# A hybrid encoder layer on eight cores: the place of the feed-forward background step and of the dt matmuls

## The diff under test

The background step of TensorE in the feed-forward blocks is taken from behind the up matmuls of a group and put between the gate and the up matmuls of the next group; the last one stays behind the last group. The other engines' background steps stay where they are. In the input projection the 8 dt matmul groups (TensorE) and their 8 copies (VectorE) go from behind the 16 channels to between z and the channels.

```diff
@@ pe_ffn
             for j in range(nf):
                 fc = fc0 + j
                 for W, pb, name, wk, wb in tiles:
+                    if name == "up" and fc > 0:
+                        bg.step(1)
                     e.wait_ge(*self.w_at(wb, wk, n, h, g))
                     for kc in range(16):
                         if fc == 0:
@@
                 for t2 in range(2):
                     self.bank[t2] = [self.A.at("silu", n, h, fc, t2)]
                     self.bank[2 + t2] = [self.V.at("ht", n, h, fc, t2)]
-                bg.step(1)
+        bg.step(1)
         yield
@@ pe_inproj1
                     n += 1
                     if tb % 2:
                         bg.step(1)
+            e.wait_ge(*self.sig("ld_wdt").at(0))
+            for tb in range(8):
+                b = n % 4
+                e.wait_all(self.bank[b])
+                for kc in range(16):
+                    ins = e.matmul(self.ps[b][:, 0:16], self.xt(ti)[:, kc, tb * 128:(tb + 1) * 128], self.wdt1[:, kc, :],
+                                   kc == 0, kc == 15)
+                ins.then_inc(*self.P.mark("dt", ti, tb))
+                self.bank[b] = [self.V.at("dt", ti, tb)]
+                n += 1
             for g in range(4):
@@
             self.pe_chT(e, ti, 14)
             self.pe_chT(e, ti, 15)
-            e.wait_ge(*self.sig("ld_wdt").at(0))
-            for tb in range(8):
...
@@ dve_inproj1
                     if tb % 2:
                         bg.step(1)
+            for tb in range(8):
+                e.wait_ge(*self.P.at("dt", ti, tb))
+                e.tensor_copy(out=self.dtraw[:, ti * 8 + tb, :], in_=self.ps[self.tokbank(ti, 16 + tb)][:, 0:16]
+                              ).then_inc(*self.V.mark("dt", ti, tb))
             for ch in range(16):
@@
-            for tb in range(8):
-                e.wait_ge(*self.P.at("dt", ti, tb))
...
```

More of the change, by code:

```diff
@@ L1105, in dve_inproj1 @@
                           ).then_inc(*self.V.mark("cv", ti, ch, k))
-            for tb in range(8):
-                e.wait_ge(*self.P.at("dt", ti, tb))
-                e.tensor_copy(out=self.dtraw[:, ti * 8 + tb, :], in_=self.ps[self.tokbank(ti, 16 + tb)][:, 0:16]
-                              ).then_inc(*self.V.mark("dt", ti, tb))
             if ti == 0:
```

## The program it belongs to

```python
h = x
h = h + 0.5 * rms_norm(swiglu(rms_norm(h, ffn1_pre), ffn1_wg, ffn1_wu, ffn1_wd), ffn1_post)   # hidden width 5504
h = h + parallel_mixer(h, ...)     # proj = u @ w_in -> q, k, v, z, xbc, dt; attention and SSD side by side
h = h + memory_xattn(h, mem, ...)
h = h + 0.5 * rms_norm(swiglu(rms_norm(h, ffn2_pre), ffn2_wg, ffn2_wu, ffn2_wd), ffn2_post)

def swiglu(x, wg, wu, wd):
    return (jax.nn.silu(x @ wg) * (x @ wu)) @ wd
# in the mixer:
xbc = jax.nn.silu(causal_dwconv(xbc, conv_w, conv_b))          # 2048 channels, 4 taps
dt = jax.nn.softplus(dt_raw + dt_bias)                          # dt_raw: 16 columns of proj
```

## Baseline

| | |
|---|---|
| time, median of 2 runs | 6342.57 us (6140.77 and 6544.36) |
| the profiled execution, own time | 6137.62 us |
| its span, slowest core (core 0) | 6136.1 us |
| spans of the 8 cores | 6095.0 to 6136.1 us |
| granted TensorE clock, mean of each core | 0.938 to 0.944 |
| TensorE busy | 5390.5 us (88%) |
| VectorE, ScalarE, GpSimd busy | 24%, 22%, 8% |
| chain that ended last: TensorE / DMA / VectorE / ScalarE | 71% / 10% / 10% / 4% |

### Profiler output for the unedited kernel

How to read it: one execution, slowest core, us unless ns; L and a number is a source line. 1 busy time by engine, 2 the same in 40 slices (tenths; PEclk the granted TensorE clock), 3 DMA queues, 4 the chain that set the end, 5 groups by cost and what they waited for, 6 DMA issues and landing times.

```text
span 6136.1 us, 65160 instructions; the slowest of 8 cores (6095.0 to 6136.1 us)
## 1 busy us (share of the span) xinstructions
PE 5390.5 (88%) x25362; PEld 2464.2 (40%) x25362; DVE 1493.2 (24%) x1860; ACT 1371.3 (22%) x2132; POOL 480.9 (8%) x369
## 2 busy tenths in 40 slices
PE   7999999999999679788565588669999998899998
PEld 4444444444444234344222243224444443344444
DVE  3111110210110352444344413762200102210003
ACT  3111001110001132222488623342100001000002
POOL 0000000000000000255100000000000000000000
PEclk7999999999999889899889899679999999999998
DMA  8755697965686976555511178767655967745554
GB/s 172 130 98 86 94 138 112 180 118 78 92 139 110 197 157 122 115 119 130 128 38 35 48 139 184 216 175 140 113 76 70 157 97 141 141 72 83 69 74 128
DMA packets 721325, 722.48 MB, mean 118 GB/s; under 512 B 77432, under 2 KB 626768, under 8 KB 720896
## 3 DMA queue, kind: packets, MB, share of 16 engines
q0 software_dynamic: 499536, 346.67, 41.5%
q1 hardware_dynamic: 220784, 371.32, 21.2%
q10 hardware_dynamic: 704, 0.33, 0.0%
HBM read 910.76 MB, written 154.14 MB: 174 GB/s over the span
## 4 chain that ended last, share of the span: by engine, by line
PE 71%; DMA 10%; DVE 10%; ACT 4%; issue 4%; SPq 0%; POOL 0%; DVEq 0%; ACTq 0%; POOLq 0%
PE ps L102 68%; DVE BIG L120 3%; DMA hT<-stg 2%; ACT BIG L108 2%; DMA stg<-hT 2%; DMA W<-ffn_wd 2%; DVE BIG L130 2%; PE ps L101 2%; DVE XT L130 1%; DVE stg L120 1%; ACT BIG L111 1%; DMA W<-ffn_wu 1%; PE ps L105 1%; DMA W<-w_out 1%; DMA W<-x_tok 1%
## 5 line engine op out<-in xcount | busy, mean ns | idle before, releaser
L102 PE MATMUL ps<-XT,W 128*128 128x512 bf16 x13312 | 3001.6, 387 | 91.2 <-ACT BIG L111 23.6
L102 PEld LDWEIGHTS ps<-XT,W 128*128 128x128 bf16 x13312 | 1322.3, 100 | 1720.8 <-issue 232.2
L102 PE MATMUL ps<-BIG,W 128*128 128x512 bf16 (+1 forms) x6848 | 1514.2, 381 | 8.4 <-DMA W<-ffn_wd 4.1
L102 PEld LDWEIGHTS ps<-BIG,W 128*128 128x128 bf16 x6848 | 672.4, 98 | 807.9 <-issue 30.9
L120 DVE TENSOR_TENSOR BIG<-sg,ps 128x512 bf16<-128x512 f32 x344 | 221.1, 684 | 2171.3 <-PE ps L102 2171.3
L108 ACT ACTIVATE sg<-ps 128x512 f32<-128x512 f32 x344 | 186.7, 595 | 1532.1 <-PE ps L102 1531.9
L108 ACT ACTIVATE BIG<-ps 128x1024 f32<-128x1024 f32 (+3 forms) x417 | 327.7, 822 | 309.8 <-PE ps L102 182.7
L101 PE MATMUL ps<-BIG,cb 128*128 128x512 bf16 (+3 forms) x608 | 154.6, 379 | 191.3 <-ACT BIG L108 190.2
L142 POOL DMA_DIRECT2D W<-ffn_wg x60 | 68.5, 1142 | 2445.0 <-PE ps L102 2431.5
L120 DVE TENSOR_TENSOR BIG<-BIG 128x1024 bf16<-128x1024 f32 (+3 forms) x160 | 170.5, 1066 | 277.5 <-ACT BIG L108 241.1
L111 ACT COPY sg<-ps 128x512 f32<-128x512 f32 x49 | 28.7, 585 | 867.4 <-PE ps L102 867.4
(11 more groups left out here) (123 smaller groups left out, 2625.7 us busy)
## 6 DMA issues: line engine op xcount, KB each, us to landing
stg<-hT SPq DMA_DIRECT2D x224, 512.0 KB, 7.2
W<-ffn_wd POOLq DMA_DIRECT2D x32, 2752.0 KB, 22.0
W<-ffn_wg POOLq DMA_DIRECT2D x52, 1536.0 KB, 15.4
W<-ffn_wu POOLq DMA_DIRECT2D x52, 1536.0 KB, 18.0
hT<-stg SPq DMA_DIRECT2D x112, 512.0 KB, 7.1
W<-w_in POOLq DMA_DIRECT2D x24, 2048.0 KB, 18.1
yraw<-sg SPq DMA_DIRECT2D x96, 256.0 KB, 4.5
stg<-yraw SPq DMA_DIRECT2D x48, 512.0 KB, 8.4
```

Source lines behind the costliest of these rows:

```text
L102: return self.e.matmul(out, lhsT=lhsT, rhs=rhs, start=start, stop=stop)
```

## Measured

| | before | changed |
|---|---|---|
| lowest time of one execution | 6127.68 us | 5988.32 us |
| profiled execution, own time | 6137.62 us | 5999.45 us |
| its span, slowest core | 6136.1 us | 5997.9 us |
| spans of the 8 cores | 6095.0 to 6136.1 us | 5923.8 to 5997.9 us |
| granted clock, mean of each core | 0.938 to 0.944 | 0.947 to 0.955 |

The changed kernel is 2.35% faster, some 144 us by the ratio; the two profiled executions differ by 138 us.

What follows compares the result with a forecast made beforehand. TensorE was taken to bound the kernel where it changes, busy 88% of the span. Savings of 91 (block 4) + 38 (block 1) + 3 (dt) = 132 us off 6140 gave 6008 us, range 5980 to 6065.

Steps and rivals of the forecast that it cites:

- Block 4, forecast 91 us: Last feed-forward block: TensorE no longer idles for the residual, saving 3.92 + 1.76 = 5.7 us a step, 16 times.
- Block 1, forecast 38 us: First feed-forward block: the diagonal matmul's 3.38 us wait shrinks to about half a microsecond, saving 4.7 us, 8 times.
- The feared milder case: First block: a gap of half a microsecond still brings the clock down, kernel at 6025 us; no separate chance given.
- Blocks 2 and 3, forecast nothing: The two blocks between: the background matmuls don't wait there, so nothing moves.
- dt, forecast 3 us net: Input projection: v uses waits behind the last channels, later channels and set-up take most back; net 3 us saved.
- The other two terms: Input projection, first half: v uses some 14 us of waits; dt and the z evictions delay the channels by 6 us.
- The strongest way to the other side: Mid-group steps find inputs late or hold up silu evictions, clock stays down, dt costs 10 us: 6150 us; no separate chance.

## Review

### Why the prediction was right, and where it was thin

The forecast was 6008 us, in a range of 5980 to 6065; the profiled execution took 5999.45 us and the measured ratio is 0.9765. The cause of the gain: in block 4, TensorE's program asked for each residual right behind the up matmuls that VectorE had to digest first, 16 times 3.92 us of idling with a lowered clock behind each; between the next gate and up matmuls the residual is 3 us old, and block 4 went from 700.7 to 608.0 us. The same move took 41.2 us from block 1. With the background step moved alone, and dt left as it was, the kernel already took 0.9754 (0.9703 to 0.9805) of the time before.

- **Block 4, forecast 91 us.** Measured 92.7. It was summed as 3.92 us of wait and 1.76 us of slower matmuls, 16 times. That the second term belongs to the idle time was shown by filling the wait with 18 useless matmuls: the matmuls behind went from 15.66 to 13.98 us, the granted clock from 0.91 to 1.00, the block by 27.0 us. The Trainium skill, page "TensorE: Matmul & The Clock Gate", section "What's actually happening", says that the array's clock is 1.2 or 2.4 GHz according to how busy it has been; the windows of block 4 agree (0.91 with idle stretches, 1.00 with them filled).
- **Block 1, forecast 38 us.** Here the diagonal matmul of every second background item waited 3.38 us. Measured 41.2. The copy out of the bank left 0.51 us of that wait, as forecast; the term was 3 us too small, as 4.7 us an item should have been 5.15. The forecast gave no reason for its 4.7: its own rows, a wait shorter by 2.9 us and matmuls shorter by 2.55 us (30.34 to 27.79), add up to 5.4 an item. The feared milder case, that half a microsecond of idling would still bring the clock down, didn't come: the matmuls behind it took 27.57 us at a granted clock of 1.00 over the block.
- **Blocks 2 and 3, forecast nothing.** Right: block 2's gate and up matmuls took 613.5 us before and 613.3 us changed, block 3's 600.9 us in both.
- **dt, forecast 3 us net.** The first half's waits behind the last channel (6.30 and 4.64 us) went and the set-up in the second half took its share back: its wait grew from 12.43 to 27.85 us, and that half took 3.1 to 4.2 us longer in each of three executions. That last loss was forecast as 5 us, a little too much. The net, 1 to 6 us by the medians of the profiles, rests on a first half that varies by 15 us from execution to execution; no timed comparison resolved it. The other two terms, 14 us gained behind the last channel and 6 us lost by the channels' later start, were not shown one by one, and that 3 us came out near is no proof of them.
- **The strongest way to the other side**, that the step in the middle finds its inputs late or holds up the silu evictions, did not happen in any size at half a group's shift: on the slowest core two residuals of 16 came late, by 5.5 us in all. It is real one half-step further: with the step a full group later in block 4, ScalarE's silu came late and TensorE waited 1.32 us at each gate, 28.0 us for the block.

About 144 us were measured by the ratio (138 by the two profiled executions) and 134 are accounted for by the two blocks. The rest is of the size of dt's few us and of the spread of the other stages between executions; more can't be said from these profiles.

### What to carry to other kernels

Where engines run fixed programs, look at what the bottleneck engine asks for right behind its own producer stage: if a side job needs something another engine makes only after digesting that stage, shift the side job on the bottleneck engine alone, by half a stage, and leave the others' order. Count the idle time and the slower matmuls behind it, here 3.92 + 1.7 us a step. Don't shift further than the consumers' order allows: at a whole stage the side job's reader held up ScalarE's main work. And a wait that disappears ahead of a stage which hangs on something else (here the set-up behind the last channel) only moves there.

### What the runs showed of the hardware

- Idle stretches of different length cost differently beyond themselves. In block 4, 3.92 us of idling 16 times with 1.06 us of transposes behind each cost another 1.7 us each, at a granted clock of 0.91; 1.32 us of idling in the same loop left the granted clock at 1.00 and the 64 matmuls at 14.25 us, 0.27 us over the 13.98 us without a wait; 0.51 us in block 1 left the clock at 1.00 too.
- Useless matmuls in a wait made this kernel faster: 288 of them (18 x 16) took block 4 from 700.7 to 673.7 us.
- With the waits gone, block 4 comes close to what the DMA engines give: on core 4 the DMA share went from 0.69 to 1.02. There the residual was late at two steps, 5.5 us in all, one of them by 4.0 us, and the block took 616 us; the fastest cores took 608.
- The input projection's first half took 284.5 to 299.2 us from z to v (medians of the cores) with the same code in three executions. Before, its DMA share was 0.85 to 0.91, and in the z part of core 4 (1960 to 2100 us) VectorE waited 103.5 us for loads of the post norm, ScalarE 85.1 us for VectorE and TensorE 47.6 us for ScalarE. Within that one execution the cores took 288.5 to 307.8 us. A stage like that can't be judged by one profile before and one after.
